# Transposes of the mixer moved from TensorE to DMAs, and the log-sigmoid of the state pass folded into its scan

## The edit

Six groups of eight transposes on TensorE in each mixer step are replaced by six transposing DMAs on SyncE's queue, which write the transposed tile to SBUF. The copies from PSUM go with them; the scale and shift of x and the two masks of the softmax weights are applied in SBUF. The first block's x and the 128x128 transpose of the window keys stay on TensorE. `w_o` and the second product with the values (`pv 1`) stand at other places of the lists. In the state pass the log-sigmoid's minimum is a Relu on ScalarE and its sum is inside the scan, and the rows of the modulation are computed at other groups.

```diff
-ROWS = {0: (0, 1, 2, 3), 1: (4, 5, 6, 7), 2: (8, 9, 10), 3: (11,)}
+ROWS = {0: (0, 1), 1: (2, 3, 4), 2: (5, 6, 7), 3: (8, 9, 10), 4: (11,)}
...
-PE_STEP = [("kqT", "t", 0), ("lra", "s", 0), ("sc", "t", 0), ("wo", "w", 0), ("kv", "s", 0), ("A", "t", 0), ("wo", "w", 1), ("U", "t", 0), ("sc", "t", 1),
-           ("v", "s", 0), ("z", "s", 0), ("v", "s", 1), ("sc", "t", 2), ("o", "t", 0), ("qb", "s", 0), ("qb", "s", 1), ("pt", "t", 0), ("D", "s", 0),
-           ("sc", "t", 3), ("q", "s", 0), ("k", "s", 0), ("pv", "t", 0), ("r", "s", 0), ("pt", "t", 1), ("r", "s", 1), ("pv", "t", 1), ("swaT", "s", 0),
-           ("ga", "s", 0), ("ga", "s", 1), ("xT", "n", 0), ("gb", "s", 0), ("y", "t", 0), ("gb", "s", 1)]
+PE_STEP = [("lra", "s", 0), ("sc", "t", 0), ("kv", "s", 0), ("A", "t", 0), ("v", "s", 0), ("v", "s", 1), ("U", "t", 0), ("sc", "t", 1), ("z", "s", 0),
+           ("wo", "w", 0), ("wo", "w", 1), ("sc", "t", 2), ("o", "t", 0), ("qb", "s", 0), ("qb", "s", 1), ("D", "s", 0), ("sc", "t", 3), ("q", "s", 0),
+           ("k", "s", 0), ("pv", "t", 0), ("r", "s", 0), ("r", "s", 1), ("swaT", "s", 0), ("ga", "s", 0), ("ga", "s", 1), ("gb", "s", 0), ("pv", "t", 1),
+           ("gb", "s", 1)]
...
-            for s in range(2, NSUB):
+            def turn_q(s):
+
+                sy.wait_ge(g_qtm.sem, g_qtm.of(s))
+                sy.wait_ge(a_qtm.sem, a_qtm.of(s, 1))
+                if s:
+                    sy.wait_ge(p_mix.sem, p_mix.of("sc", s - 1, 3))
+                sy.dma_start_transpose(out=qT[:, :, :], in_=qtm[:, :, :].rearrange("p a d -> p (a d)")).then_inc(d_qT.sem, d_qT.landed(s))
+
+            def turn_x(n):
...
+                sy.dma_start_transpose(out=hTs[n % 2][:, :, :], in_=xn[:, :]).then_inc(d_xT.sem, d_xT.landed(n))
+
+            def turn_qk(t):
...
+                sy.dma_start_transpose(out=kqT[:, :, :], in_=qk[:, :, :].rearrange("p a b -> p (a b)")).then_inc(d_kq.sem, d_kq.landed(t))
+
+            def turn_P(t, i):
+
+                sy.wait_ge(a_P.sem, a_P.of(t, 2 * i + 1))
...
+                sy.dma_start_transpose(out=PTc[:, :, :], in_=P[:, 8 * i:8 * i + 8, :].rearrange("p a k -> p (a k)")).then_inc(d_PT.sem, d_PT.landed(t, i))
+
+            def turn_y(t):
+
+                sy.wait_ge(g_y.sem, g_y.of(t))
+                if t + 1 < NSUB:
+                    sy.wait_ge(d_qT.sem, d_qT.of(t + 1))
+                if t:
+                    sy.wait_ge(p_mix.sem, p_mix.of("wo", t - 1, 1))
+                sy.dma_start_transpose(out=yT[:, :, :], in_=ybf[:, :]).then_inc(d_yT.sem, d_yT.landed(t))
+
+            for s in range(NSUB):
+                if s:
+                    turn_P(s - 1, 0)
                 if s == LAST:
                     sy.wait_ge(d_cast_up.sem, d_cast_up.of(7))
                     load_up(0, 3)
-                store_x1(s - 2)
-                if s + 2 < NSUB:
+                if s >= 2:
+                    store_x1(s - 2)
+                turn_q(s)
+                if s + 1 < NSUB:
+                    turn_x(s + 1)
+                if s:
+                    turn_P(s - 1, 1)
+                turn_qk(s)
+                if s >= 2 and s + 2 < NSUB:
                     load_x(s + 2)
+                if s:
+                    turn_y(s - 1)
...
+            turn_P(LAST, 0)
             sy.wait_ge(v_ropeq.sem, v_ropeq.of(LAST, 1))
...
             load_up(5, 9)
             load_xa(0, 1)
+            turn_P(LAST, 1)
...
             load_xa(0, 3)
+            turn_y(LAST)
...
-            def kqT_(t, a):
-                bkb = take(6, ("kqT", t), a_kqT, t)[:, :].bitcast(BF16)
-                te.wait_ge(v_km.sem, v_km.of(t))
-                for i in range(8):
-                    src = (km if i < 4 else qm)[:, (i % 4) * 128:(i % 4 + 1) * 128]
-                    m = te.transpose(bkb[:, i * 128:(i + 1) * 128], src, ident_bf[:, :])
-                done(m, p_mix, "kqT", t)
...
                 act(t[:, 0:W], bk[:, 0:W], AF.Abs, a_z, g, h, "abs")
+                act(rz[h % 2][:, 0:W], bk[:, 0:W], AF.Relu, a_z, g, h, "relu", scale=-1.0)
...
             def pre_z(g, h):
                 W = 128 * len(GROUPS[g])
-                t = pt_[h % 2]
                 after(a_z, g, h, "ln")
-                bk = banks[bank_of[("pz", g, h)]]
-                done(ve.scalar_tensor_tensor(out=t[:, 0:W], in0=bk[:, 0:W], scalar=0.0, in1=t[:, 0:W], op0=ALU.min, op1=ALU.subtract), v_ls, g, h)
-                after(v_ls, g, h)
-                done(ve.tensor_tensor_scan(out=pL[h][:, 0:W], data0=one_col.to_broadcast([128, W]), data1=t[:, 0:W], initial=0.0,
-                                           op0=ALU.mult, op1=ALU.add), v_scan, g, h)
+
+                done(ve.tensor_tensor_scan(out=pL[h][:, 0:W], data0=rz[h % 2][:, 0:W], data1=pt_[h % 2][:, 0:W], initial=0.0,
+                                           op0=ALU.add, op1=ALU.add), v_scan, g, h)
...
             def pt(t, i):
-                bkb = full(p_mix, ("pt", t, i), "pt", t, i)[:, :].bitcast(BF16).rearrange("p (h q) -> p h q", h=8)
...
-                for dst, mask, key in ((PTc, mcur_bf, (t, i, 0)), (PTp, mprev_bf, (t, i))):
-                    done(ve.tensor_tensor(out=dst[:, :, :], in0=bkb, in1=mask[:, :].unsqueeze(1).to_broadcast([128, 8, 128]), op=ALU.mult), v_PT, *key)
+
+                after(d_PT, t, i)
+                done(ve.tensor_tensor(out=PTp[:, :, :], in0=PTc[:, :, :], in1=mprev_bf[:, :].unsqueeze(1).to_broadcast([128, 8, 128]), op=ALU.mult), v_PT, t, i, 0)
+                after(v_PT, t, i, 0)
+                done(ve.tensor_tensor(out=PTc[:, :, :], in0=PTc[:, :, :], in1=mcur_bf[:, :].unsqueeze(1).to_broadcast([128, 8, 128]), op=ALU.mult), v_PT, t, i)
```

More of the change, by code:

```diff
@@ new lines @@
+ACT_STEP = [("lra", "s", 0), ("sc", "t", 0), ("kv", "s", 0), ("v", "s", 0), ("v", "s", 1), ("sc", "t", 1), ("z", "s", 0), ("sc", "t", 2), ("ln1", "w", 0),
+            ("qb", "s", 0), ("qb", "s", 1), ("o", "t", 0), ("D", "s", 0), ("ln", "n", 0), ("sc", "t", 3), ("r", "s", 0), ("r", "s", 1), ("swaT", "s", 0),
+            ("ga", "s", 0), ("ga", "s", 1), ("xT", "n", 0), ("gb", "s", 0), ("gb", "s", 1)]
+DVE_STEP = [("sc", "t", 0), ("A", "t", 0), ("kv", "s", 0), ("sc", "t", 1), ("U", "t", 0), ("wo", "w", 0), ("z", "s", 0), ("wo", "w", 1), ("ln1", "w", 0),
+            ("sc", "t", 2), ("qb", "s", 0), ("pt", "t", 0), ("qb", "s", 1), ("D", "s", 0), ("ln", "n", 0), ("o", "t", 0), ("sc", "t", 3), ("q", "s", 0),
+            ("k", "s", 0), ("pv", "t", 0), ("pt", "t", 1), ("xT", "n", 0), ("ga", "s", 1), ("pv", "t", 1)]
@@ L160 @@
 LAST, PREV = NSUB - 1, NSUB - 2
[L161 to L165, removed]
+PE_TURN = [("sc", LAST, 0), ("A", LAST, 0), ("sc", LAST, 1), ("wo", PREV, 0), ("wo", PREV, 1), ("fxT", -1, 0), ("sc", LAST, 2), ("o", LAST, 0), ("fhalo", 0, 0),
+           ("fxT", 0, 0), ("fhalo", 0, 1), ("sc", LAST, 3), ("fxT", 0, 1), ("pv", LAST, 0), ("fxT", 0, 2), ("fhalo", 0, 2),
+           ("fxT", 0, 3), ("pv", LAST, 1), ("fup", 0, 0), ("fup", 0, 1), ("fup", 0, 2), ("wo", LAST, 0), ("wo", LAST, 1), ("fup", 0, 3), ("fup", 0, 4)]
+ACT_TURN = [("sc", LAST, 0), ("fln", -1, 0), ("sc", LAST, 1), ("ln1", PREV, 0), ("fln", 0, 0), ("sc", LAST, 2), ("fxT", -1, 0), ("o", LAST, 0),
+            ("fxT", 0, 0), ("sc", LAST, 3), ("fln", 0, 1), ("fln", 0, 2), ("fxT", 0, 2), ("fln", 0, 3), ("fup", 0, 0), ("fup", 0, 1),
             ("fup", 0, 2), ("fup", 0, 3), ("ln1", LAST, 0), ("fup", 0, 4)]
-DVE_TURN = [("fst", -1, 0), ("sc", LAST, 0), ("wo", PREV, 0), ("A", LAST, 0), ("wo", PREV, 1), ("sc", LAST, 1), ("ln1", PREV, 0), ("fmod", 0, 0), ("fst", 0, 0), ("sc", LAST, 2), ("pt", LAST, 0),
+DVE_TURN = [("fst", -1, 0), ("sc", LAST, 0), ("A", LAST, 0), ("sc", LAST, 1), ("wo", PREV, 0), ("wo", PREV, 1), ("ln1", PREV, 0), ("fmod", 0, 0), ("fst", 0, 0), ("sc", LAST, 2), ("pt", LAST, 0),
             ("sc", LAST, 3), ("o", LAST, 0), ("fst", 0, 1), ("pv", LAST, 0), ("fxT", 0, 1), ("fst", 0, 2), ("pt", LAST, 1), ("fst", 0, 3), ("fxT", 0, 3), ("pv", LAST, 1),
@@ L321, in build @@
         U = r2.put("U", [128, 4, 256])
-        qm = r2.put("qm", [128, 512], BF16)
-        km = r2.put("km", [128, 512], BF16)
+        qk = r2.put("qk", [128, 2, 512], BF16)
+        qm, km = qk[:, 0, :], qk[:, 1, :]
         fbuf_at = r2.at
@@ L352, in build @@
         kTM = r0.put("kTM", [128, 4, 512], BF16)
+        rz = [r0.put("rz%d" % i, [128, 512]) for i in range(2)]
         r1 = Region(nc, p2_at, early_end)
@@ L366, in build @@
         GT = Region(nc, late_at + 4096, early_end).put("GT", [128, 4, KC, 128], BF16)
-        sh1row = r0.put("sh1row", [128, D])
+        sh1row = Region(nc, w_o_at, w_o_at + 4096).put("sh1row", [128, D])
         Gb = Region(nc, hp_at + 2 * 8192, c_start).put("Gb", [128, 4, D], BF16)
@@ L446, in build @@
                                     "cast_up", "cast_down"))
+        d_xT, d_kq, d_qT, d_PT, d_yT = (sig("d_" + n) for n in ("xT", "kq", "qT", "PT", "yT"))
         d_rowb = [sig("d_rowb%d" % i) for i in range(2)]
@@ L459, in build @@
```

(126 more changed lines are left out.)

19 lines of the change are left out of this document (4 added, 15 removed).

## What the kernel has to compute

```python
h = layer_norm(x) * (1.0 + scale1) + shift1
proj = h @ w_in[l]
qa, ka, va, ra, lra, qb, kb, vb, gates = jnp.split(proj, SPLIT_POINTS, axis=-1)
log_a = jax.nn.log_sigmoid((lra @ gla_w_lr[l] + gla_b_lr[l]).astype(jnp.float32)) / GLA_TAU
...
o_a = gla_chunked(qa, ka, va, log_a)          # S_t = diag(a_t) S_{t-1} + k_t^T v_t, o_t = q_t S_t
y_a = (rms_norm(o_a, gla_norm_g[l]) * jax.nn.silu(ra.reshape(B, S, GLA_HEADS, GLA_DV))).reshape(B, S, D)
qb = partial_rope(qb.reshape(B, S, SWA_HEADS, SWA_HD), cos, sin)
kb = partial_rope(kb.reshape(B, S, SWA_KV_HEADS, SWA_HD), cos, sin)
y_b = swa_with_sinks(qb, kb, vb, swa_sinks[l]).reshape(B, S, D)   # window of 128, banded softmax
g_a, g_b = jnp.split(gates, N_BRANCH, axis=-1)
y = jax.nn.sigmoid(g_a) * y_a + jax.nn.sigmoid(g_b) * y_b
x = layer_norm_affine(ALPHA * x + gate1 * (y @ w_o[l]), ln1_g[l], ln1_b[l])
h2 = layer_norm(x) * (1.0 + scale2) + shift2
u = h2 @ w_up[l]                              # causal depthwise convolution of 3, gated GELU, w_down, LN_2
```

## Where the time went without the edit

| | us |
|---|---|
| median of three runs | 2666.35 |
| the profiled execution's own time | 2667.69 |
| its span (slowest core) | 2665.9 |
| TensorE busy in the span | 2371.7 (89%) |
| VectorE busy | 1897.8 (71%) |
| ScalarE busy | 1514.2 (57%) |
| GpSimd busy | 1125.8 (42%) |
| DMA queue of SyncE, share of 16 engines | 14.5% |

### Profiler output for the unedited kernel

How to read it: one execution, slowest core, us unless ns; L and a number is a source line. 1 busy time by engine, 2 the same in 40 slices (tenths; PEclk the granted TensorE clock), 3 DMA queues, 4 the chain that set the end, 5 groups by cost and what they waited for, 6 DMA issues and landing times.

```text
span 2665.9 us, 50651 instructions; the slowest of 8 cores (2657.8 to 2665.9 us)
## 1 busy us (share of the span) xinstructions
PE 2371.7 (89%) x14231; PEld 1174.0 (44%) x14486; DVE 1897.8 (71%) x3864; ACT 1514.2 (57%) x3257; POOL 1125.8 (42%) x1542
## 2 busy tenths in 40 slices
PE   1677878999999999999999995699999999999997
PEld 1233344445454545444554543344444444444443
DVE  3556755777777777777777775587787878788785
ACT  1535635666666666666666664364554646455562
POOL 2111114444444434443444433245555555555554
PEclk9788999999999999999999997799999999999999
DMA  9878311432431111110000007232111110201101
GB/s 172 145 130 148 87 48 48 76 57 58 76 63 49 34 40 49 49 41 17 33 33 33 20 30 215 76 100 80 44 55 65 45 64 32 80 30 67 48 32 48
DMA packets 75537, 174.37 MB, mean 65 GB/s; under 512 B 7465, under 2 KB 44841, under 8 KB 74578
## 3 DMA queue, kind: packets, MB, share of 16 engines
q1 hardware_dynamic: 48274, 128.10, 14.5%
q0 software_dynamic: 26992, 43.03, 11.7%
HBM read 180.03 MB, written 51.40 MB: 87 GB/s over the span
## 4 chain that ended last, share of the span: by engine, by line
PE 59%; DVE 15%; issue 9%; ACT 8%; DMA 5%; POOL 2%; DVEq 1%; ACTq 0%; another core or an unknown queue 0%; SPq 0%; POOLq 0%
PE bank L996 20%; PE bank L802 15%; PE bank L1008 11%; ACT P L1029 2%; DVE mrow L1558 2%; DVE bank L1553 2%; DMA w_ga<-w_ada 2%; ACT sq L1029 2%; DVE ya L1634 2%; ACT L1029 2%; PE bank L743 1%; DVE stats L1416 1%; PE bank L905 1%; PE bank L823 1%; DMA s_rows<-rowb 1%
## 5 line engine op out<-in xcount | busy, mean ns | idle before, releaser
L996 PE MATMUL bank<-h2T,w_up 128*128 128x512 bf16 x2759 | 609.9, 380 | 25.7 <-DVE acc L1750 16.0
L996 PEld LDWEIGHTS bank<-h2T,w_up 128*128 128x128 bf16 x2816 | 275.0, 98 | 358.7 <-issue 31.0
L1008 PE MATMUL bank<-w_down_sb,fbuf 128*128 128x512 bf16 x1376 | 305.0, 379 | 1.8
L1029 ACT ACTIVATE acc<-bank,cb,cw 128x512 f32<-128x512 f32 x352 | 272.1, 778 | 41.7 <-POOL fbuf L1967 40.7
L1827 POOL TENSOR_TENSOR rn<-mv,small 128x1 f32<-128x1 f32 x162 | 34.1, 210 | 609.6 <-DVE mv L1421 608.7
L1747 DVE SCALAR_TENSOR_TENSOR acc<-bank,cw,acc 128x511 f32<-128x511 f32 x352 | 261.4, 743 | 42.0 <-ACT acc L1029 33.3
L1750 DVE SCALAR_TENSOR_TENSOR acc<-bank,cw,acc 128x510 f32<-128x510 f32 x352 | 263.3, 748 | 37.7 <-DVE acc L1747 1.4
L1967 POOL TENSOR_TENSOR fbuf<-acc,acc 128x512 bf16<-128x512 f32 x176 | 223.9, 1272 | 29.5 <-ACT acc L1029 25.8
L1008 PEld LDWEIGHTS bank<-w_down_sb,fbuf 128*128 128x128 bf16 x1408 | 136.9, 98 | 161.5 <-issue 0.6
L1553 DVE COPY_PREDICATED bank<-cst,bank 128x256 f32<-128x256 int32 x264 | 110.9, 420 | 109.6 <-PE bank L905 109.4
L1029 ACT ACTIVATE halo<-bank 128x2 f32<-128x2 f32 x352 | 60.1, 171 | 219.6 <-PE bank L996 157.9
(11 more groups left out here) (251 smaller groups left out, 4788.5 us busy)
## 6 DMA issues: line engine op xcount, KB each, us to landing
xr<-x_main SPq DMA_DIRECT2D x33, 512.0 KB, 4.6
s_x<-xr SPq DMA_DIRECT2D x33, 512.0 KB, 3.5
xa<-s_x SPq DMA_DIRECT2D x33, 512.0 KB, 3.5
xb<-s_x SPq DMA_DIRECT2D x32, 512.0 KB, 3.4
out<-xb SPq DMA_DIRECT2D x32, 512.0 KB, 2.6
xr<-x_pre SPq DMA_DIRECT2D x31, 512.0 KB, 7.8
s_up<-w_up POOLq DMA_DIRECT2D x8, 1408.0 KB, 16.2
w_up<-s_up SPq DMA_DIRECT2D x11, 1024.0 KB, 9.4
```

The lines of the kernel that those rows point to most:

```text
L996: m = te.matmul(bk[:, :], lhsT=w_up[c // 4][:, kc, (c % 4) * 128:(c % 4 + 1) * 128], rhs=h2T[:, kc, :], start=(kc == 0), stop=(kc == KC - 1))
L1008: m = te.matmul(bk[:, :], lhsT=fbuf[:, kk, s * 128:(s + 1) * 128], rhs=w_down[:, kk, half * 512:(half + 1) * 512], start=(kk == 0), stop=( ...
L1029: ac.activation(out=out, in_=in_, func=func, **kw).then_inc(s.sem, s.up(*event))
```

## Measured

Change in run time: +10.3%.

The changed kernel takes 1.1031 times as long as before (95% interval 1.1004 to 1.1058): 2941.67 us beside 2667.16 us. Times here are those of executions in which neither half of the chip ran disturbed, since the others are longer whatever the kernel is.

The account below looks back on a forecast made before the run. TensorE was taken to pace the mixer: 2666 - 89 (transposes gone) - 10 (waits for softmax weights) + 10 (late landings, turn to the feed-forward) - 5 (state pass) = 2572 us, range 2535 to 2635 us.

Parts of the forecast that it names:

- VectorE reads the weights from SBUF; neither sets the end: Mixer step: VectorE reading softmax weights from SBUF, and ScalarE losing four copies, would not set a step's end; no time counted.
- The gain on TensorE: 2.7 us a step, 89 us: Mixer: six transpose groups of 0.45 us leave TensorE's list, 2.7 us a step, 89 us less over 33 steps.
- the four of the prediction: Mixer step: ScalarE was said to lose four copies, which would not set the end of a step.
- Waits for the softmax weights: 10 us won: Mixer: TensorE's waits for softmax weights, 0.22 us in the row, may go, perhaps 0.3 us a step, 10 us in all.
- Late landings and the turn to the feed-forward: 10 us: Mixer and its end: 10 us added for late-landing transposes and the last ones queueing with loads of the up weights.
- The way to the other side: 7 us of the queue for a transposing DMA: Mixer: six DMAs take 42 us of queue, a step follows the queue, about 2850 us; slower was given 0.18.
- The state pass: 5 us won: State pass: one VectorE operation less in a chain, one ScalarE operation more beside it, 5 us less.

## Review

### Why the prediction was wrong

**The main cause.** 2572 us were forecast; the kernel took 2941.67 us instead of 2667.16, 275 us more. The softmax weights' new way, by DMA into SBUF and there multiplied by the two masks of the attention window, and the engines' lists (the fixed order of each one's work) that were rearranged around it cost the time together. With the old lists and the softmax weights transposed on TensorE again, the other four transposes left to DMAs, the kernel took 2682.4 and 2687.8 us, against 2669.4 to 2682.6 us of the kernel before, measured alongside: some 267 of the 275 us. With the lists alone put back it still took 1.0761 times the time of before, with the weights alone 1.0715 times. Each alone leaves a wait in which TensorE stands (for the masked weights, 150.0 us in 27 steps; for ScalarE's softmax weights and gate input, 163.0 us in 27 to 28 steps), so neither gives back much by itself. How the cost divides between the masks, the landing and the order of the lists is not shown, as they act on each other.

**The step that failed: "VectorE reads the weights from SBUF; neither sets the end".** The masks were put at nothing, though their source changed. They now read two operands from SBUF, and beside GpSimd's affine of x (scale and shift of the first layer norm) those of the first half of the heads take 2.08 and 2.65 us instead of 0.69 us. VectorE runs its list in order, the rotation of the queries stands behind them, and TensorE needs the bank that the rotation frees. With GpSimd's affine left out of the mixer the masks took 0.69 us and the kernel fell from 1.1031 to 1.0572 times the time of before, 122 us; with the masks lengthened by 1.06 us a step it rose by 38 us. The Trainium skill, "SBUF — State Buffer", section "Who interferes with whom", says that a VectorE instruction with two SBUF inputs contends with a GpSimd instruction that reads SBUF, that the second to issue blocks until the first is done, and that with at most one SBUF input (outside its two-port modes) it does not. The traces agree on both sides: the masks ended 0.54 and 0.55 us after GpSimd's products, and with the weights in PSUM they took 0.68 us beside the same work.

**The gain on TensorE: 2.7 us a step, 89 us.** The transposes did leave the list, but the step did not follow TensorE any longer. Busy time between 1000 and 1560 us fell from 535.53 to 458.89 us while a step grew from 37.5 to 45.0 us where nothing is cast: TensorE got 9.5 us of waits a step instead of 1.4, 3.4 us of them for VectorE's rotation and 3.4 us for ScalarE. And the granted clock fell from 1.00 to 0.89: right behind its waits it was 0.50 in the step looked at, and a matmul with `w_q` took 598 ns on average instead of 380 ns, one with `w_k` 487 ns, so part of the time was lost again while it was busy (an estimate from these means: 2.6 us a step for the eight matmuls of each). Even with lists and weights undone, the four remaining groups of transposes that TensorE no longer does (1.8 us a step at 0.45 us a group) brought nothing in the mean: steps without casts took 37.5 us, as before, while TensorE waited 27.2 us in 15 steps, 1.8 us a step, for y's transpose, which stands between the gates and `w_o`. ScalarE lost three copies, not the four of the prediction, as its scale and shift of x stayed; nothing hung on that.

**Waits for the softmax weights: 10 us won.** Before, TensorE waited 8.0 us in 26 steps ahead of their transposes, the 0.3 us a step that was counted. Those waits went with the transposes, but the wait for the masked weights, ahead of the products behind them, grew from 11.5 to 27.8 us in the same number of steps, and was 112.6 us in 24 steps when the second product stood at its old place again.

**Late landings and the turn to the feed-forward: 10 us.** Mis-sized. Steps 1 to 9, in which the up weights are cast by GpSimd's queue, take 50.1 us, against 45.0 us without casts; before the change they took 38.5 and 37.5 us. There the transposes of queries and x land after 11.3 and 10.3 us instead of 3.3, and the transpose of the second half of the softmax weights waits behind them on SyncE: about 4 us a step more than before, by nine steps some 37 us. With lists and weights undone these steps are still 3.9 us longer than before, so this cost belongs to the other transposes too; there TensorE waits 24.3 us in 7 steps for ScalarE's scale and shift of x, and ScalarE 30.4 us for the transpose of x. No run moved the casts; that they are the reason is read from when they run, and from the plain loads of x, which beside the casts landed late before the change too (12.3 us). The last interval of the mixer grew from 36.7 to 61.8 us: the first loads of x for the feed-forward are issued behind y's transpose, VectorE waits 17.94 us for them and TensorE 23.13 us behind VectorE. That is an order of SyncE's queue, and with lists and weights undone this interval still took 47.2 us. No run put these loads ahead of the transpose.

**The way to the other side: 7 us of the queue for a transposing DMA.** The time named for it, 2850 us, was nearer than the forecast, but by a mechanism that did not occur, and no row gave the 7 us. Where nothing is cast SyncE spends 1.22 to 1.26 us on most of them, six are about 7.5 us of a step of 45.0 us, and each lands after 3.1 to 3.3 us. The queue was not full; the consumers behind it stood in the wrong order, and the masks were held by GpSimd's work.

**The state pass: 5 us won.** It gained 28.3 us. In the trace TensorE's wait for the log-sigmoid on VectorE (22.7 us ahead of the G matmuls) is gone, and so are its waits for the rows of the modulation (16.0 us), which moved to other groups; ScalarE's normalised blocks and key copies took over part of the waiting (30.8 us against 11.3 us). Which of the two edits gave how much was not run apart.

### What to carry to other kernels

Before moving work off a busy engine, follow the moved data to its readers: a copy from PSUM that goes away changes where the next operation reads, and two SBUF operands on VectorE beside GpSimd work made an operation three to four times as long here. A list that is tuned for short waits has no slack for a path of 3.3 us landing plus 1.2 us issue; moving the consumers back to hide it made other in-order engines late, so a change like this is judged by its chain through all lists, not by what one engine saves. Undo the parts in pairs as well as singly: here each alone gave back 72 and 84 us of 275, both together 267 us. A queue that gets new work in order also delays what stood in it: look at the first loads of the next stage.

### What the runs showed of the hardware

- A transposing DMA of 256 KB between tiles of SBUF mostly costs SyncE 1.22 to 1.26 us of issue and lands 3.1 to 3.3 us after it when no casts run; in the same stretch a plain store of 512 KB costs 0.33 us of issue and lands after 2.6 us, a plain load 0.51 us and 3.5 us. Beside casting DMAs of 1408 KB on GpSimd's queue the transposes of x and queries needed 10.3 and 11.3 us, and SyncE spent up to 8.46 us on the issue of one; a plain load of 512 KB needed 12.3 us beside such casts in the kernel before.
- A `scalar_tensor_tensor` on two SBUF operands is held by GpSimd just as a `tensor_tensor` is (2.61 and 3.18 us; 1.21 and 1.23 us in the first step, where GpSimd rests), and GpSimd's product that began behind it ended later too, 3.14 us instead of 2.35 us. VectorE's scale and shift of x from SBUF, 310 ns where GpSimd rests, took 820 ns on average where the place of the second product made it meet GpSimd's sum for y.
